# A Trainium2 encoder layer in float32: the products of the normed input that do not feed the scan are made inside the scan's stage

**Trace summary.** How to read it: one execution, slowest core, us unless ns; L and a number is a source line. 1 busy time by engine, 2 the same in 40 slices (tenths; PEclk the granted TensorE clock), 3 DMA queues, 4 the chain that set the end, 5 groups by cost and what they waited for, 6 DMA issues and landing times. The chain is left out here.

```text
span 2396.4 us, 27378 instructions
## 1 busy us (share of the span) xinstructions
PE 2023.2 (84%) x9746; PEld 1564.9 (65%) x9746; DVE 1308.6 (55%) x1382; ACT 963.2 (40%) x1251; POOL 593.9 (25%) x326
## 2 busy tenths in 40 slices
PE   4968688695798999989799989979459999999992
PEld 3746476573587887877577767854347777777661
DVE  2779789696721122227522212211348888888883
ACT  3223223131132132136444333101147777777771
POOL 4267373754743352211100003210100000000002
PEclk7988789787699999999855559999779999999996
DMA  3312321323232231111284002231479999999997
GB/s 107 104 38 78 84 73 50 92 66 79 91 96 59 78 89 53 53 53 44 69 253 122 1 18 62 61 106 54 160 252 382 394 387 385 387 385 379 376 368 259
DMA packets 233408, 374.37 MB, mean 156 GB/s; under 512 B 10176, under 2 KB 189760, under 8 KB 208640
## 3 DMA queue, kind: packets, MB, share of 16 engines
q1 hardware_dynamic: 229456, 358.99, 44.0%
q0 software_dynamic: 3456, 12.58, 1.4%
q10 hardware_dynamic: 432, 1.96, 0.2%
HBM read 315.89 MB, written 56.03 MB: 155 GB/s over the span
## 5 line engine op out<-in xcount | busy, mean ns | idle before, releaser
L1914 DVE TENSOR_TENSOR e_w_low<-e_raw,e_w_high 128x2048 fp32r<-128x2048 f32 x192 | 432.4, 2286 | 92.3 <-ACT e_w_high L1910 92.3
L1910 ACT ACTIVATE e_w_high<-e_raw 128x2048 fp32r<-128x2048 f32 x192 | 358.3, 1916 | 63.0 <-PEq L1641 33.4
L168 PE MATMUL bank<-h_high,w_w_high 128*128 128x256 f32 x960 | 342.4, 357 | 34.1 <-issue 7.6
L168 PE MATMUL bank<-h_low,w_w_high 128*128 128x256 f32 x960 | 332.5, 346 | 0.0
L168 PE MATMUL bank<-h_high,w_w_low 128*128 128x256 f32 x960 | 331.4, 345 | 0.0
L460 POOL TENSOR_TENSOR w_w_low<-w_raw,w_w_high 128x1024 fp32r<-128x1024 f32 x76 | 192.4, 2533 | 479.8 <-ACT w_w_high L455 479.8
L168 PEld LDWEIGHTS bank<-h_high,w_w_high 128*128 128x128 f32 x960 | 192.8, 201 | 63.1 <-issue 38.3
L1926 PE MATMUL bank<-e_w_high,e_xT_high 128*96 128x512 f32 x512 | 206.3, 403 | 8.4 <-DVE e_xT_low L2004 6.8
L805 DVE SCALAR_TENSOR_TENSOR ssd_xc<-ssd_conv_in,ssd_conv_p,ssd_xc 128x774 f32<-128x774 f32 x144 | 203.0, 1410 | 10.8
L168 PEld LDWEIGHTS bank<-h_low,w_w_high 128*128 128x128 f32 x960 | 192.5, 201 | 18.9 <-issue 2.4
L168 PEld LDWEIGHTS bank<-h_high,w_w_low 128*128 128x128 f32 x960 | 191.6, 200 | 19.4
(11 more groups left out here) (264 smaller groups left out, 3861.2 us busy)
## 6 DMA issues: line engine op xcount, KB each, us to landing
e_raw<-in_w_gate SPq DMA_DIRECT2D x64, 1024.0 KB, 9.6
e_raw<-in_w_up SPq DMA_DIRECT2D x64, 1024.0 KB, 9.8
e_raw<-in_w_down SPq DMA_DIRECT2D x64, 1024.0 KB, 10.4
w_raw<-in_w_in SPq DMA_DIRECT2D x60, 512.0 KB, 4.6
ssd_decays<-decay_sums SPq DMA_DIRECT2D x48, 512.0 KB, 5.6
rows_in<-zeros SPq DMA_DIRECT2D x4, 4512.0 KB, 45.5
e_x<-rows_in SPq DMA_DIRECT2D x32, 384.0 KB, 10.5
rows_out<-e_y SPq DMA_DIRECT2D x32, 384.0 KB, 10.2
```

Source lines behind the costliest of these rows:

```text
L168: last = pe.matmul(out, lhs[k][a], rhs[k][b], start=(k == 0 and m == 0), stop=(k == n - 1 and m == 2))
L1910: act.activation(pair[n].high[:, :], core.raw[c][:, :], ACT.Copy).then_inc(high_ok, 1)
L1914: dve.tensor_tensor(pair[n].low[:, :], core.raw[c][:, :], pair[n].high[:, :].bitcast(F32), ALU.subtract).then_inc(low_ok, 1)
```

**Old kernel.**

- time, median of 3: 2407.05 us (2403.27 to 2427.87)
- profiled execution: time / span: 2398.2 us / 2396.4 us
- TensorE busy: 2023.2 us, 84% of the span
- VectorE / ScalarE / GpSimd busy: 1308.6 / 963.2 / 593.9 us
- mean granted TensorE clock: 0.868

**Task.**

```python
h = rmsnorm(x, norm_mix)
proj = h @ w_in
q, k, v, z, xbc, dt_f, dt_b, gate_a, gate_s = jnp.split(proj, split_points, axis=-1)
q = apply_rope(rmsnorm(q, q_norm), cos, sin)      # 16 heads of 64, k has 4
k = apply_rope(rmsnorm(k, k_norm), cos, sin)
a_out = window_attention(q, k, v, sink) @ w_out_attn
# ssd_branch: centred 7-tap conv and silu of xbc, scan in both directions, then
y = (forward + backward + d_skip * xs) * jax.nn.silu(z)
s_out = rmsnorm(y, ssm_norm) @ w_out_ssm
merged = sigmoid(gate_a) * a_out + sigmoid(gate_s) * s_out
x = x + merged @ w_o
x = x + hier_moe(rmsnorm(x, norm_ffn), ...)
```

**Modification.** The 44 pieces of q, k, v, z and both gates (side pieces) are multiplied between steps of the scan: twelve in each of the first three groups, eight in the last. Each result goes over one buffer on chip to a DRAM tensor and is read back by the stage that needs it. All pieces, these, those of the scan and the two output weights, form one stream through three buffers. The branch behind the scan keeps 16 pieces and its 16 elementwise tiles, the attention's output 8 pieces; query and key have none. The roots of all 20 heads of query and key are taken by one power on GpSimd over 20 x 768 means, spread back over the partitions by a matmul; the branch's root is one power too. The constants that only later stages use are loaded after the scan, and a copy of C in the scan is left out.

```diff
+RING = 3
+FIRST_TILES = (HQ * HD + 2 * HKV * HD + DI) // P
+SIDE_TILES = FIRST_TILES + 2 * D // P
+Z_TILE, GA_TILE = (HQ * HD + 2 * HKV * HD) // P, FIRST_TILES
+GS_TILE = GA_TILE + D // P
+SSM_PIECE = SG * GC + SIDE_TILES
+OUT_PIECE = SSM_PIECE + DI // P
+ALL_PIECES = OUT_PIECE + D // P
...
+SIDES, LAST_SIDES = 12, 8
+TURN = GC + SIDES
+XBC_AT = (3, 5, 7, 9, 12, 15)
+SIDE_AT = tuple(at for at in range(TURN) if at not in XBC_AT)
+STEP_SIDES = ((3,), (4,), (5,), (6, 7), (8, 9), (10, 11))
+LAST_STEP_SIDES = ((3,), (4,), (5,), (6,), (7,), ())
...
+    def __init__(self, core, sb):
+        self.raw = [sb(f"w_raw{u}", [P, KD, P]) for u in range(RING)]
+        self.pair = [Pair(sb, f"w_w{u}", [P, KD, P]) for u in range(RING)]
+        self.loaded, self.rounded, self.split, self.done = core.piece_sems
 
     def load(self, sp, n, u, columns):
-        sp.wait_ge(self.split, self.first + n + 1)
+
+        sp.wait_ge(self.split, n + 1)
         sp.dma_start(self.raw[u][:, :, :], columns).then_inc(self.loaded[u], 16)
 
     def round(self, act, n, u, turn):
 
-        act.wait_ge(self.loaded[u], 16 * (self.first // 2 + turn) + 16)
-        act.wait_ge(self.used, self.first + n + 1)
+        act.wait_ge(self.loaded[u], 16 * turn + 16)
+        act.wait_ge(self.done, 2 * n + 2)
         act.activation(self.pair[u].high[:, :, :], self.raw[u][:, :, :], ACT.Copy).then_inc(self.rounded, 1)
 
     def lower(self, pool, n, u):
 
-        pool.wait_ge(self.rounded, self.first + n + 1)
+        pool.wait_ge(self.rounded, n + 1)
         pool.tensor_tensor(self.pair[u].low[:, :, :], self.raw[u][:, :, :], self.pair[u].high[:, :, :].bitcast(F32),
                            ALU.subtract).then_inc(self.split, 1)
 
     def ready(self, pe, n):
 
-        pe.wait_ge(self.split, self.first + n + 3)
-
-    def release(self, pe):
-
-        pe.drain().then_inc(self.used, 1)
+        pe.wait_ge(self.split, n + RING + 1)
+
+    def finished(self, eng, n, s):
+
+        eng.wait_ge(self.done, 2 * RING + 2 * n + s + 1)
+
+    def multiply(self, pe, u, out, s, rhs):
+
+        products(pe, out[:, 0:SEQS[s]], self.parts(u), rhs).then_inc(self.done, 1)
...
+                def scan(g, more):
+                    sides, xbc = (SIDE_AT, XBC_AT) if more else (range(LAST_SIDES), ())
+
+                    def project_side(n):
+
+                        project(number(g, sides[n]), sides[n] % RING)
 
                     pe.wait_ge(silu_done, GC * g + 4)
                     pe.wait_ge(y_ok, NT * g + NT - 1)
@@ -621,6 +694,7 @@
                                                 xc[:, c, POS[t]:POS[t] + P], core.ident)
                         last.then_inc(tr_mm, 1)
 
+                    project_side(0)
                     pe.wait_ge(silu_done, GC * g + 5)
                     for j, (t0, n) in enumerate(HALVES):
                         pe.wait_ge(tr_left, 8 * g + 5 + j)
@@ -638,8 +712,11 @@
                                              start=True, stop=True)
                         last.then_inc(cb_mm, 1)
 
+                    project_side(1)
                     pe.wait_ge(tr_left, 8 * g + 8)
                     for n, (t, d, _) in enumerate(STATES):
+                        if n == NST // 2:
+                            project_side(2)
                         pe.wait_ge(xend_ok, NST * g + n + 1)
                         if n >= 2:
                             pe.wait_ge(st_ok, NST * g + n - 1)
@@ -647,16 +724,18 @@
                                   start=True, stop=True).then_inc(st_mm, 1)
                     pe.wait_ge(cb_ok, 2 * g + 2)
                     pe.wait_ge(st_ok, NST * g + NST)
-                    pe.wait_ge(cT_ok, g + 1)
                     for t in range(NT):
                         if more:
-                            project(g + 1, t)
+                            project(number(g, xbc[t]), xbc[t] % RING)
                         if t >= 2:
                             pe.wait_ge(y_ok, NT * g + NT + t - 1)
                         for d in range(2):
                             if (t, d) in ENTERS:
-                                pe.matmul(core.bank[off_banks(t)[d]][:, :], cT[:, POS[t]:POS[t] + P],
+                                pe.matmul(core.bank[off_banks(t)[d]][:, :], xc[:, 5, POS[t]:POS[t] + P],
                                           state[:, ENTERS[t, d], :], start=True, stop=True)
+                        step_sides = (STEP_SIDES if more else LAST_STEP_SIDES)[t]
+                        for n in step_sides[:1]:
+                            project_side(n)
                         pe.wait_ge(decay_ok, NT * g + t + 1)
                         pe.wait_ge(xdt_ok, NT * g + t + 1)
                         for e in range(HPG):
@@ -666,25 +745,32 @@
                                                  x_dt[t % 2][:, d, e * SP_:(e + 1) * SP_],
                                                  start=(d == 0), stop=(d == 1))
                         last.then_inc(y_mm, 1)
+                        for n in step_sides[1:]:
+                            project_side(n)
 
                 pe.sem_inc(y_mm, NT)
-                for ct in range(GC):
-                    project(0, ct)
+                for n in range(GC):
...
+                def leave_side(g, at, n):
+
+                    act.wait_ge(side_out, 16 * (SIDES * g + n))
+                    for s in range(2):
+                        w.finished(act, number(g, at), s)
+                        act.activation(side[:, by_sequence(s)], core.bank[s][:, 0:SEQS[s]], ACT.Copy).then_inc(left, 1)
+                    w.round(act, number(g, at + RING), at % RING, turn(g, at + RING))
...
+                def scan(g, more):
+                    sides, xbc = (SIDE_AT, XBC_AT) if more else (range(LAST_SIDES), ())
                     differences(g, 0)
-                    for n, (t, d, _) in enumerate(STATES):
-                        pool.wait_ge(tr_left, 8 * g + t + 1)
-                        if n >= 2:
-                            pool.wait_ge(st_mm, NST * g + n - 1)
-                        pool.tensor_tensor(by_head(x_end[n % 2][:, :]), by_head(xs[:, t, :]),
-                                           heads(table(g, "to_end", t, d), SP_), ALU.mult).then_inc(xend_ok, 1)
+                    for n in range(2):
+                        ends(g, n)
+                    lower(g, sides[0])
+                    for n in range(2, 4):
+                        ends(g, n)
+                    lower(g, sides[1])
+                    for n in range(4, NST):
+                        ends(g, n)
                     inputs(g, 0)
                     differences(g, 1)
+                    lower(g, sides[2])
                     for t in range(NT):
                         if t + 2 < NT:
                             differences(g, t + 2)
                         if t + 1 < NT:
                             inputs(g, t + 1)
-                        if more and t + 2 < GC:
-                            lower(g + 1, t + 2)
-                        if ahead and t + 2 >= GC:
-                            lower(g + 2, t + 2 - GC)
+                        if more:
+                            lower(g, xbc[t])
+                        for n in (STEP_SIDES if more else LAST_STEP_SIDES)[t]:
+                            lower(g, sides[n])
...
+                def store_side(g, at, n):
+
+                    sp.wait_ge(left, 2 * number(g, at) + 4)
+                    sp.dma_start(core.projected[bass.ds((SIDES * g + n) * P, P), :], side[:, :]).then_inc(side_out, 16)
...
+                def project(m):
+                    n = SSM_PIECE + m
+                    core.pieces.ready(pe, n)
+                    if m >= 2:
+                        pe.wait_ge(o_left if m < OUT + 2 else merged, m - 1 if m < OUT + 2 else m - OUT - 1)
+                    for s in range(2):
+                        core.pieces.multiply(pe, n % RING, core.bank[2 * (m % 2) + s], s, half_of(m // OUT, s))
+
+                for ct in range(CUT):
+                    transposes(ct)
+                for ct in range(CUT, NZ):
+                    transposes(ct)
+                    if ct in BETWEEN:
+                        pe.wait_ge(y_ok, CUT)
+                        project(BETWEEN[ct])
+                for m in range(len(BETWEEN), OUT):
+                    project(m)
+                    if m == len(BETWEEN):
+                        pe.wait_ge(gated, NZ)
+                        pe.wait_ge(summed, NZ + 1)
+                        for s in range(2):
+                            last = pe.matmul(core.bank[4 + s][:, 0:SEQS[s]], core.ones, total[:, by_sequence(s)],
+                                             start=True, stop=True)
+                        last.then_inc(mean_mm, 1)
+                pe.wait_ge(y_ok, NZ)
+                for c in range(OUT):
+                    project(OUT + c)
...
+                    act.activation(zs[ct % NZS][:, :], zs[ct % NZS][:, :], ACT.Silu).then_inc(silu_ok, 1)
+
+                def tile(ct):
```

(268 more changed lines are left out.)

684 lines of the change are left out of this document (203 added, 481 removed).

**Estimate beforehand.** It took TensorE's weight pieces to bound the later product stages and, after the change, the scan's groups with projections; 202, 72 and 50 us saved (324), less 205 us paid in the scan, gave 2288 us, between 2235 and 2345.

**After the run.** The kernel now needs 3.1% more time.

The changed kernel takes 2486.47 us (median of 10, 2460.52 to 2496.03) against 2408.28 us (median of 10) of the kernel before: a ratio of 1.0313 with a 95% interval of 1.0262 to 1.0364. It is slower by 3%; 2288 us was forecast. The profiled execution took 2474.94 us, its span is 2473.1 us, mean granted clock 0.856.

What follows compares the result with a forecast made beforehand.

Steps and rivals of the forecast that it cites:

- one power: Query and key: the power is listed among the exposed work there, with no time of its own.
- exposed work of query and key: Query and key without its 12 pieces: reloading, means, one power, spread and swap leave about 88 us, 50 less.
- the branch: Middle stage behind the scan: loses 24 pieces, about 204 us, and takes 190 instead of 392 us.
- The scan's price: Scan: taking in 44 pieces costs 205 us, 180 for three groups and about 25 for the last.
- The strongest way to the other side: Scan: old waits stay beside new pieces, full 374 us paid, about 2457 us; chance of slower 0.04.
- Attention and its output: Attention stays at 246 us; its output loses 8 gate pieces and a load, 154 to about 82, 72 less.
- The rest: Stages outside those changed: the experts stay as they were.
- The sum: Whole kernel: 324 us less in later stages, 205 us given back by the scan, net 119 us less.

**Why the prediction was wrong.**

**What decided the outcome.** The change is slower because each of its two reciprocal roots is one power instruction on GpSimd over 768 columns, 122.6 and 122.7 us long, and both stand where TensorE runs dry: 102 us idle in the branch behind the scan, 122 us in query and key. With both roots made by ScalarE and VectorE instead, the kernel took 2265 us, 5.5% faster than before (ratio 0.945, 0.937 to 0.953); with only the branch's root so made, 2378 us. The 2265 us lie 23 under the forecast of 2288 and inside its range of 2235 to 2345. The 221 us between the changed kernel's 2486 and 2265 turn a gain of about 140 us into a loss of about 80.

**The step that failed** was the price of "one power". The forecast listed it among the exposed work of query and key (88 us in all, it was 202) and gave it no time of its own; in the branch (190 us forecast, 300 measured) it was not priced at all. No row of the kernel before had a power wider than one column. There are six of them, in the norm; count, min/median/max ns, first and last start:

```profile
L187 POOL TENSOR_TENSOR norm_rstd<-norm_mean,const x6: 567/718/1038, 8.8 to 23.7; 128x1 f32<-128x1 f32 x6
```

Six short instructions look harmless, but nothing in them tells what a column costs. Powers of 96, 192 and 384 columns, set into the attention stage where GpSimd has no other work, took 15.6, 30.9 and 61.5 us: 0.16 us a column, the same for 20 partitions as for 128. Means of 20 heads laid 20 x 768 thus pay for 768 columns. The Trainium skill ("GPSIMD Engine Reference", section "Performance versus the Vector engine") puts a tensor_tensor add at about 2.6 cycles an element, 4497 ns at N=2048. The multiply of 192 columns measured here, 0.51 us, lies near the estimate of 0.42 us that this gives (192/2048 of 4497 ns); the power, 60 times the multiply, does not follow it. The same page (section "Q7-to-SBUF extended addressing") has each of the engine's cores work on its own 16 partitions, which agrees with 20 and 128 partitions taking the same 30.9 us.

**Why the branch stalls too.** Two things hold TensorE there. The first is GpSimd's queue: GpSimd also splits the weight pieces, in the order of its program. No piece was split from 928.8 to 1051.5 us, and TensorE lasted on the ready ones only to 951.5 us. The second is the root itself, and it comes only two pieces later in the program (TensorE, then VectorE):

```python
                    if m >= 2:
                        pe.wait_ge(o_left if m < OUT + 2 else merged, m - 1 if m < OUT + 2 else m - OUT - 1)
...
                dve.wait_ge(rstd_ok, 1)
                for c in range(OUT):
...
                    dve.tensor_tensor(into, into, gate[:, :], ALU.mult).then_inc(merged, 1)
```

Counted from 0, TensorE stood before piece 8 of 16 (`m = 8`, with `OUT = 8`). From piece 10 on it waits for `merged`, which VectorE raises only behind the root. So with the splits out of the power's way it could have done pieces 8 and 9, about 17 of the 102 us by an estimate of 8.5 us a piece, and would then have waited for the root all the same. This is read from the program and the trace. No run separates the two, and cutting the power into parts between the splits was not tried.

**The scan's price** was near the forecast: 205 us more for the 44 pieces, 175 measured. A group takes 200 us (205 forecast), and the last one, where 25 us more were forecast, 10 more. TensorE's waits in the scan before, 125 to 560 us (waited for: us, times, longest):

```profile
PE bank L664 <- DVE ssd_decays L818: 35.5, 11, 8.6
PE bank L646 <- POOL ssd_x_end L767: 25.1, 12, 9.7
```

and after, 125 to 725 us, the two longest:

```profile
PE bank L175 <- DVE ssd_state L955: 7.8, 2, 3.9
PE bank L693 <- ACT ssd_xs L787: 4.3, 6, 1.2
```

Of the old waits on the decays (35.5 us) and the state inputs (25.1 us) 2.7 us are left, those on the state inputs; the rest is filled with products, and the clock rose from 0.84 to 0.98 and more. The strongest way to the other side that the forecast named, old waits staying beside the new pieces for 374 us, did not happen. The kernel came out slower all the same, by a way that the forecast had not thought of.

**The branch, query and key without the powers**: 201 and 85 us in the run with both roots moved, against forecasts of 190 and 88. Attention and its output took 82 us less, 72 forecast (246 us had been taken for attention; it is 237).

**The rest** was taken as unchanged and is 12 us longer. In the experts TensorE waits oftener for its rows (before, then after):

```profile
PE bank L1934 <- DMA e_x<-rows_in: 34.8, 6, 33.3
```

```profile
PE bank L1906 <- DMA e_x<-rows_in: 43.8, 20, 33.9
```

That is 9 of the 12 us; the loads land after a median of 15.0 instead of 10.5 us, and after 14.8 to 15.3 us in the other kernels with the change. Why was not examined.

**The sum**: -119 us was forecast and +77 measured, 196 us apart. The scan missed by -30, the branch by +110, query and key by +114, attention and its output by -10, the rest by +12. The 102 + 122 us that TensorE stood idle behind the two powers are more than the whole miss; without them the forecast would have been some 30 us too high, about as much as it was in the scan.

**What to carry to other kernels.**

Before a new kind of instruction goes on the path, find a row of that operation at that width; a row of one column tells nothing of the cost of a column. On an engine that also feeds another one in program order (here the splits of weights), a long instruction stalls the fed engine from the moment the prepared work runs out. Look also for the first place where the result itself is needed: here it came two pieces later, so freeing the queue alone would have won little. Moving independent products into a stage that waits on a chain paid here as the rows said: the pieces at their full-clock price went into the old waits, which all but vanished.

**What the runs showed of the hardware that was not expected.**

A GpSimd power (tensor_tensor, float32, exponent broadcast) costs 0.16 us a column whatever the number of partitions (15.6 us at 96 columns, 122.6 at 768), against 0.51 us for a multiply of 192 columns. 139 us of such powers beside attention did not visibly lengthen the kernel (2253 us in one execution against a median of 2265). With TensorE busy 96 to 97% of the scan's groups the granted clock was 0.98 to 0.99 of 2.4 GHz, and 0.50 of it from 960 to 1040 us, while TensorE stood idle behind the first power.
